# A two-layer hybrid attention encoder: turned groups inside projections, values projected first, the second layer's A weights loaded by pairs

### What does this kernel compute?

```python
for l in range(DEPTH):
    mod = silu(c) @ w_ada[l] + b_ada[l]
    sh_m, sc_m, g_m, sh_f, sc_f, g_f = split(mod, 6)
    h = modulate(rms_norm(x, norm_mix_g[l]), sh_m, sc_m)
    x = x + g_m * hybrid_mixer(h, ...)
    h = modulate(rms_norm(x, norm_ffn_g[l]), sh_f, sc_f)
    x = x + g_f * swiglu(h, w_ffn_in[l], w_ffn_out[l])
return rms_norm(x, final_norm_g)

def hybrid_mixer(h, ...):
    proj = h @ w_in
    qa, ka, va, qb, kb, vb, fb, qc, kc, vc, gates = split(proj)
    o_a = sliding_window_sink_attention(qa, ka, va, sinks)
    o_b = forgetting_attention(qb, kb, vb, fb + b_forget)
    o_c = chunked_relpos_attention(qc, kc, vc, rel_table)
    y = stack(o_a, o_b, o_c) through w_branch          # (b, s, 3, D)
    return sum(sigmoid(gates) * y, branches) @ w_out
```

### What was edited?

Pairs project values, then queries, then keys, where it was queries, keys, values. A Turn that is due is put into the filler once two quarters of a projection are done, or at the latest when it is some steps overdue; before, it stood right behind the second Score after its group. In the second layer the six weight units of A come as three units of double size, and the last of these is asked for ahead of the squares of the last group of frames. The steps of A still hold both key heads. The diff, without the second of two equal edits for the half of a unit:

```diff
--- before.py
+++ after.py
@@ -42,8 +42,8 @@
 Square = namedtuple("Square", "nn which l g c on")
 SumSq = namedtuple("SumSq", "nn which l g bank bn tn")
 Scale = namedtuple("Scale", "nn which l g c on tn last")
-ProjF = namedtuple("ProjF", "key u g h bank bn")
-ProjV = namedtuple("ProjV", "key u g q bank bn")
+ProjF = namedtuple("ProjF", "key u half g h bank bn")
+ProjV = namedtuple("ProjV", "key u half g q bank bn")
 Keep = namedtuple("Keep", "key l stage s p i g bank bn")
 Vectors = namedtuple("Vectors", "x")
 LoadX = namedtuple("LoadX", "l g after")
@@ -88,6 +88,7 @@
         self.open_bank = None
         self.closed = {6: 0, 7: 0}
         self.clock = 0
+        self.quarters = 0
 
     def put(self, it):
         self.items.append(it)
@@ -118,6 +119,14 @@
         return u
 
+    def ask(self, n):
+        if self.order is None:
+            return
+        for _ in range(n):
+            self.put(Weight(self.asked, *self.order[self.asked]))
+            self.asked += 1
+
+
     def ada(self, l, jb, bank=None, n=1):
         us = [self.unit("wada", l * 24 + jb + i, 2048, i > 0) for i in range(n)]
         if bank is None:
@@ -154,15 +163,18 @@
 
     def a_begin(self, l):
-        return [(c, self.unit("win", l * 30 + c, 1024, c > 0)) for c in range(6)]
+        if l == 0:
+            return [(c, self.unit("win", c, 1024, c > 0), 0) for c in range(6)]
+        us = [self.unit("win2", l * 30 + c, 2048, c > 0) for c in range(0, 6, 2)]
+        return [(c, us[c // 2], c % 2) for c in range(6)]
 
     def a_group(self, l, pro, g, at=None, then=None):
-        for c, u in pro:
+        for c, u, half in pro:
             b = 4 + self.turn("db", 4)
             bn = self.bank(b)
             key = (l, "A", 0, c, g)
             for h in range(4):
-                self.put(ProjF(key, u, g, h, b, bn) if c < 5 else ProjV(key, u, g, h, b, bn))
+                self.put(ProjF(key, u, half, g, h, b, bn) if c < 5 else ProjV(key, u, half, g, h, b, bn))
             self.put(Keep(key, l, "A", 0, 0, c, g, b, bn))
             if c == at:
                 then()
@@ -181,17 +193,19 @@
 
     def pair_proj(self, l, stage, s, p):
         base = l * 30 + (6 if stage == "B" else 18) + p * 3
-        for i in range(3):
+        for i in (2, 0, 1):
             u = self.unit("win", base + i, 1024)
             for g in range(NG):
                 key = (l, stage, p, i, g)
                 b, bn = self.open()
                 for h in range(4):
-                    self.put(ProjF(key, u, g, h, b, bn) if i < 2 else ProjV(key, u, g, h, b, bn))
+                    self.put(ProjF(key, u, 0, g, h, b, bn) if i < 2 else ProjV(key, u, 0, g, h, b, bn))
                     if h < 3:
+                        self.quarters = h + 1
                         yield 2
                 self.put(Keep(key, l, stage, s, p, i, g, b, bn))
                 self.close(b)
+                self.quarters = 0
                 yield 2
 
     def forget(self, l):
@@ -256,27 +270,29 @@
         for half in v.ends:
             self.put(Norm(v.gid, v.stage, v.l, half, v.bn[half]))
         if 1 in v.ends:
-            self.pend.append([False, True, v])
-
-
-    def settle(self):
+            self.pend.append([2, v])
+
+
+
+    def settle(self, filler=None):
         keep = []
         for f in self.pend:
-            if f.pop(0):
-                v = f[0]
-                kept = self.open_bank
-                b, bn = self.open()
-                self.put(Turn(v.gid, v.stage, v.l, v.p, v.g, v.m, b, bn))
-                self.close(b)
-                self.open_bank = kept
-            else:
+            if f[0] > 0 or filler is not None and self.quarters < 2 and f[0] > -3:
                 keep.append(f)
+                continue
+            v = f[1]
+            kept = self.open_bank
+            b, bn = self.open()
+            self.put(Turn(v.gid, v.stage, v.l, v.p, v.g, v.m, b, bn))
+            self.close(b)
+            self.open_bank = kept
         self.pend = keep
 
     def flush(self):
         self.values()
-        while self.pend:
-            self.settle()
+        for f in self.pend:
+            f[0] = 0
+        self.settle()
 
     def run_steps(self, steps, filler, total):
         n = len(steps)
@@ -286,7 +302,10 @@
         for i in range(n):
             score, values = steps[i]
             self.put(score)
-            self.settle()
+            for f in self.pend:
+                f[0] -= 1
+            if filler is None:
+                self.settle()
             if i == 0:
                 self.values()
             mark = len(self.items)
@@ -301,6 +320,9 @@
                         cool = i - c
                         break
                     given += c
+                    self.settle(filler)
+                if filler is None:
+                    self.settle()
 
             late = []
             if self.held is not None and self.held.ends:
@@ -426,13 +448,15 @@
             else:
                 tail([self.unit("wfo", l * 12 + J * 4 + pr, 2048, pr > 0) for pr in range(4)], J, nj)
 
-    def out_norms(self, us, l, sub, J, nk, which, nl, after_group=None):
+    def out_norms(self, us, l, sub, J, nk, which, nl, after_group=None, ahead=0):
         prev = None
         for g in range(NG):
             self.out_group(us, l, sub, J, nk, g, (which, nl),
                            None if prev is None else lambda prev=prev: self.norm_end(prev))
             if after_group is not None:
                 after_group(g)
+            if g == NG - 1:
+                self.ask(ahead)
             prev = self.squares(which, nl, g)
         return prev
 
@@ -471,7 +495,7 @@
                 left = []
 
                 def tail(us, J, nj):
-                    left.append(self.out_norms(us, 0, "d", J, nj, "m", 1, lambda g: self.put(StoreX(g))))
+                    left.append(self.out_norms(us, 0, "d", J, nj, "m", 1, lambda g: self.put(StoreX(g)), 1))
                 self.ffn(0, True, lambda: self.norm_end(last), tail)
                 pro = self.a_begin(1)
                 self.a_group(1, pro, 0)
@@ -714,7 +738,7 @@
                 if it.h == 0:
                     w.wait_ge("unit", it.u)
                     bank(it.bank, it.bn)
-                wv = unit_k(it.u, 1024, 8)
+                wv = unit_k(it.u, 1024, 8, it.half * 1024)
                 for kc in (2 * it.h, 2 * it.h + 1):
                     w.wait_ge("ht", "m", it.key[0], it.g, kc)
                     i = mm(e, PS[it.bank][:, :], wv[:, kc, :], HT[:, kc, sl(it.g)], kc == 0, kc == 7)
...
@@ -1138,8 +1162,12 @@
             if t is Weight:
                 if it.u >= NS:
                     w.wait_ge("unit read", it.u - NS)
-                e.dma_start(out=WS[:, it.u % NS, 0:it.n], in_=dram[it.src][it.idx], max_dma_last_dim=4096).then_inc(
-                    *s_unit[it.u % NS].up(("unit", it.u)))
+                if it.src == "win2":
+                    i = e.dma_start(out=WS[:, it.u % NS, :].rearrange("p (a n) -> p a n", a=2),
+                                    in_=win_d[it.idx:it.idx + 2].rearrange("a p n -> p a n"), max_dma_last_dim=4096)
+                else:
+                    i = e.dma_start(out=WS[:, it.u % NS, 0:it.n], in_=dram[it.src][it.idx], max_dma_last_dim=4096)
+                i.then_inc(*s_unit[it.u % NS].up(("unit", it.u)))
             elif t is Square and it.on == "pool":
                 w.wait_ge("xt", it.which, it.l, it.g, it.c)
                 if it.nn > 0:
```

### What does the profiler show before the change?

How to read it: one execution, slowest core, us unless ns; L and a number is a source line. 1 busy time by engine, 2 the same in 40 slices (tenths; PEclk the granted TensorE clock), 3 DMA queues, 4 the chain that set the end, 5 groups by cost and what they waited for, 6 DMA issues and landing times.

```text
span 2593.2 us, 46735 instructions; the slowest of 8 cores (2587.6 to 2593.2 us)
## 1 busy us (share of the span) xinstructions
PE 2463.9 (95%) x17944; PEld 1297.6 (50%) x17944; DVE 1034.5 (40%) x1815; ACT 916.7 (35%) x1198; POOL 297.8 (11%) x356
## 2 busy tenths in 40 slices
PE   3899999999999999999989899998999999999998
PEld 1456666744444444444435566676444444444443
DVE  1664434334445323132265444333444462322326
ACT  2466675542224310101143576645222261011012
POOL 3411010000002100100130100000000120000002
PEclk8999999999999999999999999999999999999999
DMA  9315322212224643333432111121222522222213
GB/s 206 63 17 81 59 38 64 32 19 37 37 43 122 91 72 49 67 68 62 90 115 31 17 19 27 22 64 20 37 37 37 108 71 42 41 41 41 41 25 130
DMA packets 66535, 148.36 MB, mean 57 GB/s; under 512 B 6592, under 2 KB 19456, under 8 KB 64272
## 3 DMA queue, kind: packets, MB, share of 16 engines
q0 software_dynamic: 55712, 99.76, 24.9%
q1 hardware_dynamic: 10608, 45.61, 5.2%
HBM read 228.12 MB, written 16.97 MB: 95 GB/s over the span
## 4 chain that ended last, share of the span: by engine, by line
PE 86%; DVE 5%; DMA 3%; issue 3%; ACT 1%; POOL 1%; DVEq 0%; POOLq 0%; ACTq 0%
PE ps L680 74%; PE ps L679 12%; DMA sb_WS<-win 1%; DMA sb_WS<-wada 1%; DVE sb_W L1023 1%; DVE sb_W L1021 1%; DVE sb_RCP L1080 1%; DVE sb_OTM L1086 1%; ACT sb_PT L930 1%; POOL sb_W L1160 0%; DVE sb_XT L988 0%; DVE sb_TMPF L997 0%; DVE sb_RCP L1076 0%; ACT sb_HT L908 0%; DVE sb_XT L1124 0%
## 5 line engine op out<-in xcount | busy, mean ns | idle before, releaser
L680 PE MATMUL ps<-sb_HT,sb_WS 128*128 128x512 bf16 (+1 forms) x5760 | 1334.5, 381 | 41.6 <-DMA sb_WS<-win 11.5
L680 PEld LDWEIGHTS ps<-sb_HT,sb_WS 128*128 128x128 bf16 (+1 forms) x5760 | 551.3, 98 | 694.8 <-issue 74.6
L930 ACT ACTIVATE sb_PT<-ps 128x1024 bf16<-128x1024 f32 x454 | 463.9, 1024 | 338.8 <-PE ps L679 331.2
L680 PE MATMUL ps<-sb_W,sb_WS 128*128 128x512 bf16 x1920 | 418.0, 379 | 0.6 <-DVE sb_W L1131 0.6
L955 ACT ACTIVATE sb_TMPF<-ps 128x512 f32<-128x512 f32 x176 | 104.7, 597 | 696.0 <-PE ps L680 696.0
L1131 DVE TENSOR_TENSOR sb_W<-ps,sb_TMPF 128x512 bf16<-128x512 f32 x176 | 121.4, 691 | 484.5 <-PE ps L680 471.8
L680 PEld LDWEIGHTS ps<-sb_W,sb_WS 128*128 128x128 bf16 x1920 | 187.5, 98 | 226.7 <-issue 1.6
L679 PE MATMUL ps<-sb_W 128*128 128x512 bf16 (+3 forms) x1212 | 295.1, 333 | 0.0
L1124 DVE SCALAR_TENSOR_TENSOR sb_XT<-ps,sb_modT,sb_XT 128x512 f32<-128x512 f32 x256 | 186.4, 748 | 154.2 <-PE ps L680 153.6
L949 ACT ACTIVATE sb_TMPF<-ps 128x512 f32<-128x512 f32 x192 | 114.6, 597 | 376.1 <-PE ps L680 372.7
L679 PEld LDWEIGHTS ps<-sb_W,sb_PT 128*128 128x128 bf16 x3792 | 174.4, 97 | 94.0 <-issue 37.0
(11 more groups left out here) (76 smaller groups left out, 1308.3 us busy)
## 6 DMA issues: line engine op xcount, KB each, us to landing
sb_WS<-wada POOLq DMA_DIRECT2D x48, 512.0 KB, 9.3
sb_WS<-wfi POOLq DMA_DIRECT2D x44, 512.0 KB, 6.4
sb_WS<-wmg POOLq DMA_DIRECT2D x48, 384.0 KB, 5.4
sb_XT<-x SPq DMA_DIRECT2D x8, 2048.0 KB, 18.1
sb_WS<-win POOLq DMA_DIRECT2D x60, 256.0 KB, 4.7
sb_WS<-wfo POOLq DMA_DIRECT2D x24, 512.0 KB, 6.1
xs<-sb_XT SPq DMA_DIRECT2D x4, 2048.0 KB, 7.2
sb_XT<-xs SPq DMA_DIRECT2D x4, 2048.0 KB, 17.5
```

Source lines behind the costliest of these rows:

```text
L680: return e.matmul(o, lhsT=l_, rhs=r_, start=st, stop=sp)
L930: i = e.activation(out=PTF[:, pp * 1024:(pp + 1) * 1024], in_=PSA[:, base * GS:(base + 2) * GS], func=AF.Exp)
```

### What were the times without the change?

| what | value |
|---|---|
| median time | 2594.17 us |
| time of the profiled execution | 2594.98 us |
| its span on the slowest core | 2593.2 us (cores 2587.6 to 2593.2) |
| granted TensorE clock, mean of a core | 0.987 to 0.992 |
| busy: TensorE, its weight loads, VectorE, ScalarE, GpSimd | 2463.9, 1297.6, 1034.5, 916.7, 297.8 us |
| share of TensorE in the chain that ended last | 86% |

### Did it help?

Slower: a run takes 0.63% more time than it did.

The kernel became slower: 2610.76 us median against 2594.17 us, a ratio of 1.0063 (95% interval 1.0049 to 1.0078), or about 16 us. Some executions of all kernels here were disturbed by a clock that fell on a whole die, so results are given as ratios of undisturbed executions, and a time worked out from one is the ratio times 2594 us.

A forecast was written before the change was run, and what follows sets the result against it. The prediction took TensorE, busy 95% of the span, to bound the kernel. Credits of 12 + 5.8 + 9 us against 27 us of new waits came to about nothing, and it named 2591 us, between 2576 and 2604.

The forecast's parts named there:

- the stalls: TensorE waits for keys projected last: 2.2 us after eight pairs of B, 1.2 us at eight other passages, 27 us lost.
- the zeroed set: In layer 1, values first hides the first query projection's wait for GpSimd to zero the set: 5.8 us gained.
- The turns: Turns' waits of 7.0 and 4.4 us for evictions vanish in the second half of a projection: 9 us gained.
- The weights by pairs: At the seam of the layers, A's weights asked for by pairs end TensorE's wait and slow matmuls: 12 us gained.
- The rival named: Moved turns delay evictions of projections by some 0.3 us each for 96 turns: 2620 us, no chance of its own given.

### Why was the prediction wrong?

- **Main cause.** The change projects keys last, and the first scores of the next pair need all keys. So TensorE stops at every passage between sets of steps until VectorE has made the last key eviction: 29.7 us in 16 waits, with half clock behind some of them. With the order of the projections alone put back the kernel took 0.9913 of the time before, with the whole change 1.0063; beside the other parts the order thus costs 39 us and outweighs them all. With values still first but queries last, and scores waiting only for their own group of queries, it took 0.9891: the stalls, not the early values, are the cost.
- **The stalls were foreseen, their price was not.** The prediction had put 27 us on the stalls, from the old trace's evictions of 0.68 and 1.41 us, and 29.7 us came. It stopped at idle time. Against the kernel with the order put back the changed one has 27.3 us more idle in the attention stages (69.2 less 41.9) and also 22.4 us more at half clock (28.1 less 5.7). At half speed that is an estimated 11 us lost, and 27.3 and 11 us come to 38 us; the three stages together are 36 us longer (866.0 against 829.9), and the ratios of the slowest cores give 39 us. This second price was a missing term. The idle sum nets the 4.3 us at the zeroed set that the new order gives back.
- **A second wait of the order was missed too, but it is small.** Late in a pair of C the key evictions stand behind the norms of a finished group, and two of 1.41 us each follow one another. A key projection then waits 1.21 us for its bank, three times in each layer, 7.3 us in all (timeline of VectorE, then of TensorE):

```profile
433.57 2.84 DVE L1047 CAST sb_W<-ps 64x512 bf16<-64x512 f32 x4
```

```profile
435.12 1.02 PE L704 MATMUL ps<-sb_HT,sb_WS 128*128 128x512 bf16 x4 [1.21 <-DVE sb_W L1047]
```

  In the kernel before, projections of C waited for key and value evictions as well, 4.9 us over both layers (2.1 and 2.8), and those waits are gone; the net price is about 2 us.
- **The turns.** The prediction took off 9 us for turns put into the second half of a projection, where it expected their bank to be free. With the old order they do give 12 us (0.9959 without them, 0.9913 with them): B shrinks by 16.5 us and A grows by 6.1 us. A's loss was not foreseen. There a projection's second half can come within 1 us of the eviction that the turn's bank needs, since that eviction is queued behind two norms. The changed kernel shows it on TensorE and VectorE:

```profile
147.13 1.03 PE L704 MATMUL ps<-sb_HT,sb_WS 128*128 128x512 bf16 x4
149.80 0.38 PE L704 MATMUL ps<-sb_identb,sb_OTM 128*128 128x128 bf16 x4 [1.64 <-DVE sb_W L1045]
```

```profile
147.03 0.42 DVE L1110 TENSOR_TENSOR sb_OTM<-ps,sb_RCP 128x256 bf16<-128x256 f32 x1 [0.17 <-DVE sb_RCP L1104]
147.38 0.15 DVE L1100 TENSOR_TENSOR sb_RCP<-ps,sb_expsink 128x4 f32<-128x4 f32 x1
147.63 0.18 DVE L1104 RECIPROCAL sb_RCP<-sb_RCP 128x4 f32<-128x4 f32 x1
147.91 0.42 DVE L1110 TENSOR_TENSOR sb_OTM<-ps,sb_RCP 128x256 bf16<-128x256 f32 x1
148.25 1.40 DVE L1045 TENSOR_SCALAR sb_W<-ps 64x512 bf16<-64x512 f32 x2
```

  In the kernel as changed the credit did not arrive: with the turns alone put back it took 1.0055 of the time before, with them moved 1.0063, and the intervals overlap. The waits for evictions in front of the turns, 11.4 us before, are 14.0 us after (6.9, 3.8 and 3.3), 12.0 us of them in A:

```profile
  DVE sb_W L1047: 6.9, 4
  DVE sb_W L1038: 3.8, 8
  DVE sb_W L1045: 3.3, 2
```

  B gains 16.5 us from the moved turns with the old order and only 5.5 us with the new one. The waits tell at least part of the reason: with values first and the turns left in their old place, the turns wait 4.6 us for evictions in all, no longer 11.4 us. The new order alone takes away most of what the moved turns were to save, and the prediction counted it as a credit of the turns. In A both orders lose by the moved turns, 6.1 and 6.7 us.
- **The weights by pairs were right.** The prediction took off 12 us; alone they made the kernel 0.9959 of the time before, 10.6 us.
- **The zeroed set was right.** The prediction took off 5.8 us for a query projection that waited behind the zeroing in layer 1, and that wait is gone.
- **The rival named** (moved turns delaying 96 evictions, 2620 us) is not what happened: with the turns alone put back the time stayed where it was, 1.0055 against 1.0063.

In sum, the prediction set credits of 27 us against a debit of 27 us; the 2591 us that it named are 3 us less than its own sum gives. Against the kernel before, its terms inside the attention stages (27 of stalls, less 5.8 and 9) come to 12 us of idle time, and the table has 19.4 us (69.2 less 49.8): mainly the turns' 9 us failed. At half clock the table has 20.5 us more (28.1 less 7.6), an estimated 10 us lost, where the prediction had nothing. With 10.6 us gained at the seam that makes about 19 us by the medians of the cores, and 16 us were measured on the slowest core.

### What carries over to other kernels?

When work is reordered, look at which result the next stage needs first and how long its eviction takes; whatever is produced last should be what is needed last, or be waited for piece by piece. Price a stall of a busy TensorE by its idle time and by the half clock that may follow it. A change of several parts should be measured part by part: here one part cost 39 us and hid 23 us of gain. Parts can also overlap: the order cost 25 us or 39 us, depending on the place of the turns.

### What did the runs show of the hardware?

A stall of 2.2 us in a stretch that is otherwise busy was followed by a granted clock of 0.50 (1.2 GHz) on some cores and not on others that run the same instructions and wait as long: in layer 0 the changed kernel shows stretches at half clock in B on five of the eight cores, for 13.7 us or more, while cores 1, 3 and 6 show none, and B there takes 205.7 to 205.9 us against 210.8 to 214.7 us. In layer 1 all eight cores show them. The Trainium skill ("TensorE: Matmul & The Clock Gate", section "A second HAM failure mode: psum-queue depth-cycling") tells that frequent short idle times of TensorE between groups of matmuls, from cycling PSUM banks, make the clock swing between its two levels. This case's trace agrees in part: half clock in the attention stages goes from 7.6 to 28.1 us with the stalls and to 1.7 us in the kernel with queries last. But most of the idle time here is a wait for evicted keys and not for a free bank, and three cores show no half clock in B of layer 0 beside the same stalls.

An eviction of 128 rows in two halves of 64 costs twice one of 128 rows: 1.41 us for 2 x (64x512), 0.69 us for 128x512. Keys are evicted in two halves and values in one piece, which made keys the longer tail.
